# Prompt attention in rounds of two units on TensorE

**Trace summary.** How to read it: one execution, slowest core, us unless ns; L and a number is a source line. 1 busy time by engine, 2 the same in 40 slices (tenths; PEclk the granted TensorE clock), 3 DMA queues, 4 the chain that set the end, 5 groups by cost and what they waited for, 6 DMA issues and landing times.

```text
span 1236.8 us, 19650 instructions
## 1 busy us (share of the span) xinstructions
PE 1211.6 (98%) x6846; PEld 949.6 (77%) x6846; DVE 694.5 (56%) x1524; ACT 324.6 (26%) x736; POOL 278.7 (23%) x444
## 2 busy tenths in 40 slices
PE   7999999999999999999999999999999999999999
PEld 6887657877788667666788886788888888888887
DVE  6866355765565451151388705268777888863331
ACT  3422523544444421121121025122122121210000
POOL 6541002343433623333340100221010010100000
PEclk9999999999999999999999999999999999999999
DMA  6532475332334799897613620122222222402240
GB/s 234 202 123 85 141 261 185 90 86 77 102 97 147 230 355 339 274 358 254 223 36 136 257 101 18 52 68 86 86 74 84 81 85 86 147 16 94 94 161 19
DMA packets 83636, 174.59 MB, mean 141 GB/s; under 512 B 11377, under 2 KB 49074, under 8 KB 82642
## 3 DMA queue, kind: packets, MB, share of 16 engines
q1 hardware_dynamic: 67810, 123.79, 30.0%
q10 hardware_dynamic: 11568, 39.06, 8.6%
q0 software_dynamic: 4160, 10.49, 2.5%
HBM read 163.21 MB, written 10.09 MB: 140 GB/s over the span
## 4 chain that ended last, share of the span: by engine, by line
PE 88%; DVE 4%; SPq 2%; issue 2%; ACT 2%; DMA 2%; POOL 0%; ACTq 0%; DVEq 0%; POOLq 0%
PE ps L2973 20%; PE ps L3010 11%; PE ps L1870 9%; PE ps L661 7%; PE ps L2679 6%; PE ps L1336 5%; PE ps L2780 4%; PE ps L2692 4%; PE ps L754 3%; PE ps L1239 2%; PE ps L1267 2%; PE ps L650 1%; PE ps L1253 1%; PE ps L2833 1%; PE ps L653 1%
## 5 line engine op out<-in xcount | busy, mean ns | idle before, releaser
L2973 PE MATMUL ps<-arena 128*128 128x272 f32 x1120 | 257.1, 392 | 0.7 <-DVE arena L3342 0.7
L2973 PEld LDWEIGHTS ps<-arena 128*128 128x128 f32 x1120 | 212.7, 190 | 44.9 <-DVE arena L3342 1.1
L1870 PE MATMUL ps<-arena 128*128 128x272 f32 x512 | 121.9, 395 | 0.5 <-PE ps L1970 0.5
L3010 PE MATMUL ps<-arena 128*128 128x272 f32 x528 | 121.8, 392 | 0.0
L1870 PEld LDWEIGHTS ps<-arena 128*128 128x128 f32 x512 | 95.8, 190 | 27.0 <-issue 8.3
L3010 PEld LDWEIGHTS ps<-arena 128*128 128x128 f32 x528 | 100.3, 190 | 20.7
L1336 PEld LDWEIGHTS ps<-arena 128*128 128x128 f32 x768 | 88.2, 192 | 12.9 <-issue 12.4
L1336 PE MATMUL ps<-arena 128*128 128x128 f32 (+1 forms) x768 | 93.8, 279 | 3.0 <-DVE arena L1464 1.8
L661 PE MATMUL ps<-arena 128*128 128x272 f32 x392 | 91.4, 394 | 0.0
L661 PEld LDWEIGHTS ps<-arena 128*128 128x128 f32 x392 | 74.1, 190 | 16.4 <-issue 1.5
L2627 ACT ACTIVATE arena<-arena 128x560 f32<-128x560 f32 x44 | 35.3, 848 | 159.7 <-DVE arena L3357 152.9
(11 more groups left out here) (396 smaller groups left out, 1853.8 us busy)
## 6 DMA issues: line engine op xcount, KB each, us to landing
arena<-in_w_close SPq DMA_DIRECT2D x68, 512.0 KB, 3.5
arena<-in_pages_cmp SPq DMA_DIRECT2D x128, 128.0 KB, 2.1
arena<-in_past_va ACTq DMA_DIRECT2D x6, 2048.0 KB, 12.4
arena<-in_w_down SPq DMA_DIRECT2D x16, 704.0 KB, 5.9
arena<-in_past_ka ACTq DMA_DIRECT2D x6, 1792.0 KB, 11.4
arena<-in_w_close ACTq DMA_DIRECT2D x16, 512.0 KB, 6.8
arena<-in_w_proj SPq DMA_DIRECT2D x15, 512.0 KB, 3.5
arena<-in_pages_ks SPq DMA_DIRECT2D x96, 64.0 KB, 3.8
```

Source lines behind the costliest of these rows:

```text
L1870: last_one = pe.matmul(ps[:, gate_bank(q), 0:HALF], ring[:, n % CLOSE_RING, k * P:(k + 1) * P], m.h[:, k, half * HALF:(half + 1) * HALF], ...
L2973: last = pe.matmul(ps[:, bank(f, i), 0:HALF], w[:, k * P:(k + 1) * P], halved[:, rhs, k, :], start=(k == 0), stop=(k == 3))
L3010: last = pe.matmul(ps[:, down_bank(i, j), 0:HALF], w[:, k * P:(k + 1) * P], rhs[:, k, :], start=(k == 0), stop=(k == KH - 1))
```

**Starting point.**

| what | before |
|---|---|
| median of 3 runs | 1239.92 us (1239.75 to 1241.35) |
| the profiled execution's span | 1236.8 us |
| TensorE busy | 1211.6 us, 98% |
| VectorE busy | 694.5 us, 56% |
| ScalarE busy | 324.6 us, 26% |
| prompt attention | from 198.7 us to about 426 us |
| time of L1336 / L1267 / L1253 from 198 to 425 us | 96.4 / 36.0 / 34.6 us |

**Reference program.**

```python
def project(h, pos, W):
    ...
def window_sample(q, qpos, k, v, kpos):
    s = jnp.einsum('nqgrd,nkgd->ngrqk', q, k).astype(jnp.float32) * (HEAD_DIM ** -0.5)
    dist = qpos[:, None] - kpos[None, :]
    p, _ = softmax_stats(s, (dist >= 0) & (dist < WIN_B))
    return jnp.einsum('ngrqk,nkgd->nqgrd', p.astype(v.dtype), v)
def nsa_prompt(qb, kvb, gb, W):
    ...
    kc = compress(kvb[:, :, 0], W['pe_cmp'][0], W['w_cmp1'][0], W['w_cmp2'][0])
    vc = compress(kvb[:, :, 1], W['pe_cmp'][1], W['w_cmp1'][1], W['w_cmp2'][1])
    o_cmp, imp = compressed_attention(qb, pos, kc, vc, n_sel)
    ...
    o_win, _ = banded_attention(qb, kvb[:, :, 4], kvb[:, :, 5], WIN_B - 1)
    return gate_branches(gb, o_cmp, o_slc, o_win)
def layer_prompt(x, mem, W):
    ...
    oa = dilated_prompt(qa, ka, va)
    ob = nsa_prompt(qb, kvb, gb, W)
    x = x + merge(oa, ob, gm, W)
```

**Patch.** TensorE takes two units a round: both scores, then both values of the units four and three back, then the turn of a unit, other work, the turn of the next unit, other work. ScalarE copies turned rows directly behind the exponents. The pieces of the compression begin on even steps; three of them are spread over three steps. The score buffers become one for each length instead of four of full length, and `vc` moves into the room set free. The fill of the last steps grows from two quarters of the gates to four, in halves, and the sample stage has two fewer.

```diff
-    score, prob_t = at(31608, 4, 2, T), at(35704, 2, 2, T)
+    score = [at(first, 2, (qt + 1) * P) for qt, first in enumerate((31608, 31864, 32376, 33144))]
+    vc, prob_t = at(34168, 2, P), at(35704, 2, 2, T)
...
+    SPREAD = (5, 9, 13)
+
     def first_step(s, kv):
-        return 4 + (2 * s + kv) * 5 // 2
+        n = 2 * s + kv
+        return 4 + 2 * (n + sum(n > k for k in SPREAD))
 
     def last_step(s, kv):
-        return first_step(s, kv) + 1
+        return first_step(s, kv) + (2 if 2 * s + kv in SPREAD else 1)
...
-    for t in range(STEPS + 4):
-        if t < U:
-            s_users.append(("unit", t))
-        if t == P_SMALL:
-            s_users.append(("prompt_small", 0))
-        if t == C_SCORES:
-            s_users.append(("cmp", 0))
-        s_users += [("small", s) for s in range(NSEQ) if seq_step(s) + 3 == t]
+    for pair in range(0, STEPS + 5, 2):
+        s_users += [("unit", t) for t in (pair, pair + 1) if t < U]
+        for t in (pair, pair + 1):
+            if t == P_SMALL:
+                s_users.append(("prompt_small", 0))
+            if t == C_SCORES:
+                s_users.append(("cmp", 0))
+            s_users += [("small", s) for s in range(NSEQ) if seq_step(s) + 3 == t]
...
-    FILL = (U - 4, U)
+    FILL = U - 6
...
+                if 0 <= t - 2 < U:
+                    take_turned(t - 2)
+                if t == C_TURN:
+                    act.wait_ge(t_full, t_index["cmp", 0] + 1)
+                    act.copy(c_prob_t[:, :, :], ps[:, 4:6, :]).then_inc(t_out, 1)
...
-                if 0 <= t - 2 < U:
-                    take_turned(t - 2)
-                if t == C_TURN:
-                    act.wait_ge(t_full, t_index["cmp", 0] + 1)
-                    act.copy(c_prob_t[:, :, :], ps[:, 4:6, :]).then_inc(t_out, 1)
...
-                if t == FILL[0] + 1 and gate is not None:
-                    gate()
-
-        steps(0, FILL[0])
-        m.end_of_prompt_act = lambda gate: steps(FILL[0], STEPS + 4, gate)
+                if gate is not None and t % 2 == 1 and t <= U + 1:
+                    gate((t - FILL) // 2)
+
+        steps(0, FILL)
+        m.end_of_prompt_act = lambda gate: steps(FILL, STEPS + 4, gate)
...
-        def steps(first, last, fills=()):
-            for t in range(first, last):
-                if t < U:
-                    scores(t)
-                if t in (1, 2):
-                    pe.wait_ge(m.val_out, m.NVAL - 2 + t)
-                if t == P_SMALL:
-                    prompt_small()
-                if t == C_SCORES:
-                    cmp_scores()
-                for s in range(NSEQ):
-                    if seq_step(s) + 3 == t:
-                        small(s)
-                for s, kv in HALVES:
-                    if last_step(s, kv) == t:
-                        piece(s, kv, ODD)
-                for s, kv in HALVES:
-                    if first_step(s, kv) == t:
-                        piece(s, kv, BOTH)
-                        piece(s, kv, EVEN)
-                if t == P_PROJ:
-                    prompt_project(1)
-                if t in fills:
-                    fills[t]()
-                if t == C_TURN + 1:
-                    cmp_turn()
-                    values(t - 3)
-                    turn(t - 2)
-                    continue
-                if 0 <= t - 2 < U:
-                    turn(t - 2)
-                if 0 <= t - 3 < U:
-                    values(t - 3)
-                if t == P_PROJ - 1:
-                    prompt_project(0)
+        def between(t, fills):
+
+            if t == P_PROJ - 1:
+                pe.wait_ge(m.val_out, m.NVAL - 1)
+                prompt_project(0)
+            if t == P_PROJ:
+                prompt_project(1)
+            if t == P_SMALL:
+                prompt_small()
+            for s in range(NSEQ):
+                if seq_step(s) + 3 == t:
+                    small(s)
+            for s, kv in HALVES:
+                first, last = first_step(s, kv), last_step(s, kv)
+                if t == first:
+                    piece(s, kv, BOTH)
+                    if t == C_TURN:
+                        cmp_turn()
+                if t == (first if last == first + 1 else first + 1):
+                    piece(s, kv, EVEN)
+                if t == last:
+                    piece(s, kv, ODD)
+            if t in fills:
+                fills[t]()
+            if t == C_SCORES:
+                cmp_scores()
+
+        def two_units(t, fills=()):
+            for i in (t, t + 1):
+                if i < U:
+                    scores(i)
+            for i in (t - 4, t - 3):
+                if 0 <= i < U:
+                    values(i)
+            for i in (t - 2, t - 1):
+                if i == 0:
+                    pe.wait_ge(m.val_out, m.NVAL)
+                if 0 <= i < U:
+                    turn(i)
+                between(i + 2, fills)
 
         pe.wait_ge(m.tile_done, m.NJOB)
-        steps(0, FILL[0])
-        m.end_of_prompt = lambda fills: steps(FILL[0], STEPS + 4, fills)
+        for t in range(0, FILL, 2):
+            two_units(t)
+
+        def end_of_prompt(fills):
+            for t in range(FILL, U + 4, 2):
+                two_units(t, fills)
+
+        m.end_of_prompt = end_of_prompt
...
-            if t >= 3 and t - 3 < U and units[t - 3][2] == QT - 1 and units[t - 3][1] != SLC:
-                j, kind, _ = units[t - 3]
+            if t >= 4 and t - 4 < U and units[t - 4][2] == QT - 1 and units[t - 4][1] != SLC:
+                j, kind, _ = units[t - 4]
...
-    GATE_AT = ((0, 3, 5, 7, 9, 10, 12, 14, 16), (16, 18, 20, 22, 24, 25, 27, 29, 32))
+    GATE_AT = ((0, 5, 7, 9, 11, 12, 14, 16, 18), (18, 20, 22, 24, 26, 27, 29, 30, 32))
...
-        return 7 if q < 2 else (5, 6, 7)[(q - 2) % 3]
+        return 7 if q < 5 else (5, 6, 7)[(q - 5) % 3]
...
-        def gates(first, last):
-            for q in range(first, last):
-                n, half = divmod(q, 2)
+        def gate_part(q, part):
+            n, half = divmod(q, 2)
+            if part == 0:
                 if q == 0:
                     pe.wait_ge(m.h_scaled, QT + 1)
                     pe.wait_ge(m.proj_free, 2 + 2 * NSEQ)
-                if q == 1:
-                    pe.wait_ge(gate_out, 1)
-                if q == 2:
+                elif q < 5:
+                    pe.wait_ge(gate_out, q)
+                elif q == 5:
                     pe.wait_ge(m.t_out, m.turns_done)
-                if q == 3:
+                elif q == 6:
                     pe.wait_ge(m.o_out, 8)
+                else:
+                    pe.wait_ge(gate_out, q - 2)
                 if half == 0:
                     pe.wait_ge(chunk_in[n % CLOSE_RING], 16 * (n // CLOSE_RING + 1))
-                if q >= 4:
-                    pe.wait_ge(gate_out, q - 2)
-                for k in range(KD):
-                    last_one = pe.matmul(ps[:, gate_bank(q), 0:HALF], ring[:, n % CLOSE_RING, k * P:(k + 1) * P],
-                                         m.h[:, k, half * HALF:(half + 1) * HALF], start=(k == 0), stop=(k == KD - 1))
+            for k in range(4 * part, 4 * part + 4):
+                last_one = pe.matmul(ps[:, gate_bank(q), 0:HALF], ring[:, n % CLOSE_RING, k * P:(k + 1) * P],
+                                     m.h[:, k, half * HALF:(half + 1) * HALF], start=(k == 0), stop=(k == KD - 1))
+            if part == 1:
                 last_one.then_inc(gate_full, 1)
+
+        def gates(first, last):
+            for q in range(first, last):
+                gate_part(q, 0)
+                gate_part(q, 1)
...
-        m.end_of_prompt({m.FILL[q]: (lambda q=q: gates(q, q + 1)) for q in range(2)})
-        gates(2, GATE_AT[0][1])
+        m.end_of_prompt({m.FILL + n: (lambda n=n: gate_part(n // 2, n % 2)) for n in range(8)})
+        gates(4, GATE_AT[0][1])
```

More of the change, by code:

```diff
@@ L938, in attend_prompt @@
     pages, w1 = at(17016, 2, NPAGE, 256), at(25208, 2, 2, 8, P)
-    vc = at(29304, 2, P)
     mask_dil, mask_causal, mask_cmp, live = at(29560, T), at(30072, T), at(30584, QT, C), at(30708, QT)
@@ L1092, in on_pool @@
         pool.memset(c_score[:, :, :, 31:32], 0.0).then_inc(cleared, 1)
+        pool.wait_ge(m.val_out, m.NVAL)
         pool.memset(vc[:, :, :], 0.0).then_inc(cleared, 1)
-        pool.wait_ge(m.val_out, m.NVAL)
         pool.wait_ge(m.sample_out, 1)
@@ L1134, in exps @@
             for e in range(2):
-                last = act.activation(score[:, i % 4, e, 0:n], score[:, i % 4, e, 0:n], ACT.Exp,
+                last = act.activation(score[units[i][2]][:, e, :], score[units[i][2]][:, e, :], ACT.Exp,
                                       bias=low[:, i % 4, e:e + 1], scale=-1.0,
@@ L1252, in turn @@
                 for k in range(units[i][2] + 1):
-                    last = pe.transpose(ps[:, 4 + e, k * P:(k + 1) * P], score[:, i % 4, e, k * P:(k + 1) * P],
+                    last = pe.transpose(ps[:, 4 + e, k * P:(k + 1) * P], score[units[i][2]][:, e, k * P:(k + 1) * P],
```

(8 more changed lines are left out.)

**Predicted.** TensorE was taken to bound the stage. Scores 4.6 and values 4 us (8.6), plus 1.5 of waits saved, against 1.5 of new waits and 0.6 at the sample stage's end: net 8 us less, 1232 us, range 1227 to 1238.5.

**After the run.** The kernel now needs 0.55% less time.

The kernel after takes 1233.72 us (median of 4 runs, 1232.93 to 1234.85) against 1239.84 us before (4 runs, 1239.28 to 1241.35). The ratio is 0.9945, with a 95% interval of 0.993 to 0.996: 6.1 us faster. The profiled executions span 1232.6 and 1236.8 us, 4.2 us apart; that is less than 6.1 because the one of the kernel before is among its shorter ones (later executions of the same kernel spanned 1236.2 to 1238.7 us).

A forecast was written before the change was run, and what follows sets the result against it.

The forecast's parts named there:

- The direction and the mechanism of the gain: Whole kernel: faster by over 0.2% at chance 0.87, by saving what TensorE loses between groups of unlike matmuls.
- That TensorE bounds the stage and no other engine's load matters: Between 300 and 350 us: TensorE busy 48.25 of 50 us, VectorE 27.74, ScalarE 22.79.
- Scores: Prompt's attention on TensorE: a joined pair of scores saves 0.2 us, in 23 more pairs 4.6 us.
- Values, with one fewer change to and from a turn: Prompt's attention on TensorE: joined values and one fewer passage through a transposition save 0.17 us in 24 pairs, 4 us.
- New waits: Sooner first turn, and third and fourth scores needing evictions behind the prompt's projection: 1.5 us lost; two old waits save 1.5.
- The end of the sample stage: Two quarters of gate work move out of the sample stage, leaving less to fill its end: 0.6 us lost.
- The danger named: Bursts of eviction, exponent, weighting and copy expose 0.5 us in each of 24 rounds: 12 us back, about 1244 us.

**Why the prediction was right, and which of its terms were off.**

The forecast was 1232 us with a range of 1227 to 1238.5; the kernel took 1233.7 against 1239.8. The direction and the mechanism of the gain were right. That the sum came out near is partly luck: the grouping brought more than forecast and the sample stage too, and new waits with a slower clock behind them took most of it back.

The main cause of the measured gain is that TensorE, which is busy for 98% of the span, changes less often between three kinds of matmuls: scores (64 rows of weights), values (64 columns) and whole ones. Before, each unit had three such changes (into scores, into values and into whole matmuls); after, two units share three, so about 72 of 144 are gone in 48 units. Measured from start to start and less the waits, by timelines over the prompt's attention:

| us | before | after | after, waits removed |
|---|---|---|---|
| scores | 36.1 | 33.1 | 30.8 |
| values | 33.7 | 32.6 | 30.3 |
| turns | 31.2 | 29.7 | 28.5 |
| pieces of the compression | 88.6 | 90.4 | 88.2 |
| sum | 189.6 | 185.8 | 177.8 |
| waits | 6.8 | 9.5 | 3.4 |

The last column is the kernel after with only the lists of VectorE and ScalarE reordered, and one group of TensorE; in the execution of the table all of it ran at the full granted clock, so it shows the grouping undisturbed: 11.8 us less than before. By that, an estimate for one change is 11.8 / 72 = 0.16 us on the mean; the kinds of change need not all cost the same. That this is what the grouping brings was shown from the other side as well. With the values put back behind the turns and the scores left in pairs the kernel took 1242.0 us, 8.3 more than the kernel after, with as long waits. With rounds of one unit, scores and values side by side but not paired, it took 1247.5, 13.8 more; longer waits and a clock that differed from execution to execution have a part in that, but its shortest execution, at a mean granted clock of 0.999, still took 1244.5, and four units' scores and values took 3.03 and 2.79 us as before the change (2.95 and 2.80), where pairs take 2.56 and 2.48. The Trainium skill, in "TensorEngine Tiling (Array Packing)", section "Key Properties", says that a change of tiling mode drains TensorE. The trace agrees so far as each removed change saves time (two short scores 0.86 us together against 0.42 + 0.63 apart); it doesn't show the drain itself.

Point by point:

- That TensorE bounds the stage and no other engine's load matters: right for the load, but not for the order of the lists, as below.
- Scores, forecast 23 pairs x 0.2 = 4.6 us: measured 5.3 with the waits removed (3.0 in the kernel after, slow stretches included).
- Values, with one fewer change to and from a turn, forecast 4 us: measured, in the kernel without the new waits, 3.4 for the values and 2.7 for the turns, 6.1 together. This term was too small, since turns gain nearly as much as the values do.
- New waits, forecast 1.5 us against 1.5 saved: this is the step that failed. The waits grew by 2.7 us. They were partly foreseen (the prompt's projection ahead of the evictions), but not the place or the size (the sixth scores, not the third and fourth, and 2.67 us in one wait), nor that a piece of the compression's work that is spread over three steps instead of two puts an add on VectorE ahead of an eviction while its product is still to come. That made VectorE stand 4.29 us in one case, and TensorE's scores wait in three rounds, up to 1.79 us.
- The clock was not in the sum at all, and it cost most: 185.8 against 177.8 us is 8.0 us for the same matmuls, and the three slow stretches alone are 7.7 us of it (3.0, 3.1 and 1.6). The granted clock was 0.74, 0.72 and 0.89 in the windows from 212 to 225, 240 to 252 and 330 to 345 us, which hold the largest waits; that is 1.2 GHz instead of 2.4 for part of each. With the waits removed the clock stayed at 1.00 in all of them in the profiled execution, and the kernel took 1222.1 us, 11.6 less (mean granted clock 0.997 to 1.000, against 0.993 to 0.994). The same windows ran at 1.00 before the change, with waits of 1.23 us at most.
- The end of the sample stage, charged 0.6 us for two fewer gate quarters to fill it: wrong in sign. No exposed end shows, and 2.2 us were gained at the last dilated values, where TensorE stood still inside a group of four matmuls that has no wait inside. Nobody had reckoned with that, and it is luck. With only two quarters of the gates among the last units, as before the change, the gap was there again and the stage took 176.57 us, as before, against 166.80; the kernel took 1238.6 us, 4.9 more, which is the gap and up to 2.8 us of longer waits. In the two kernels with the gap a 16 KB load of instructions started only as the group did, 499 and 518 instructions behind the load before it; in the four without it started 4.7 to 5.0 us ahead, 232 to 237 instructions behind. So late code is the likely cause, argued and not shown by a run of its own.
- The danger named, 0.5 us of an exposed chain in each of 24 rounds: it did not come. In most rounds TensorE waits for nothing; its waits stand at six places of the list.

In sum: grouping 11.8 us less, waits 2.7 and the slow stretches 8.0 more, the sample stage 2.2 less, and 1.3 us less in smaller groups: 4.6 us, where the two profiled executions are 4.2 apart and the medians 6.1.

**What to carry to other kernels.**

When TensorE is the limit and works in several shapes, count the changes of shape in one turn of its list, measure one from start to start, and put equal shapes side by side; what stands next to what matters less than that both come in pairs. Then go through the lists of the other engines again: an instruction that waits for a late product must not stand ahead of the eviction that TensorE needs next, even where the engine has half its time free. A wait of 1 to 3 us is dearer than it looks if the granted clock falls behind it, so price a wait with the slow stretch that follows it. And when a gap is marked "issue" inside a group that waits for nothing, look at the loads of instructions before you look at the data.

**What the runs showed of the hardware.**

In the kernel after, waits of TensorE of 2.67 us at 213 us, of 1.13 and 0.69 us at 241, and of 1.79 and 1.31 at 334 stand with matmuls at the lower of the two clocks, for about 4 to 7 us each. At 241 us the matmuls were slow directly behind the wait of 1.13 us:

```profile
241.02 1.23 PE L1242 MATMUL ps<-arena 64*128 64x256 f32 x4 [1.13 <-DVE arena L1500]
242.93 1.54 PE L1270 MATMUL ps<-arena 128*64 128x128 f32 x12 [0.69 <-DVE attended L1443]
```

Waits of 1.54 and 0.83 us in the kernel with the waits removed, and of 1.23 us in the kernel before, were not followed by slow ones. So the length of a single wait does not decide it. Nor does the kernel alone: with rounds of one unit the same kernel ran at a mean granted clock of 0.989 to 0.999, in 1251.1 to 1244.5 us.

In "TensorE: Matmul & The Clock Gate", section "HAM oscillation — how this bites in real kernels", the Trainium skill tells of long waits for DMA that throttle the array again and again. Here shorter waits, for VectorE and ScalarE, did it, at three places and for about 8 us in all.

TensorE stood still for 1.15 and 1.57 us inside a group of four matmuls without a wait, in the two kernels where a load of instructions came 499 and 518 instructions behind the one before it; everywhere else it came at most 367 behind.
